# TensorE's entry into the recurrent stage and the channel mixer, and the order of the first up-projection blocks

### What is the reference?

```python
h = layer_norm(x, ln_in_g, ln_in_b)
p = h @ w_in                                # attention and RWKV columns
# att = windowed attention(p); rw_out = RWKV-7 scan(p)
m = concatenate([att, rw_out], -1) @ w_out
h = layer_norm(ALPHA * h + m, ln1_g, ln1_b)
up = h @ w_up                               # 2 * 5632 columns
ext = concatenate([conv_prev, up], axis=1)
c = conv_b + sum(ext[:, i:i + T] * conv_w[i] for i in range(3))
gate, val = c[..., :D_FF], c[..., D_FF:]
h = layer_norm(ALPHA * h + (gelu(gate) * val) @ w_down, ln2_g, ln2_b)
```

### What does the change do?

TensorE no longer waits for the end of the stage before in two places: ahead of each recurrent stage and ahead of the channel mixer. What remains are waits on the data that it reads, on the weights and on PSUM banks. In the channel mixer all three engines go by a new order: the first column block (columns 0 to 353 of h1T, of the halo and of the part from DRAM) of up tiles 0 to 5 comes first, then the remaining blocks, tile by tile. The halo copy into h1T moves from the channel mixer's start to the start of the last output stage, with an event of its own. ScalarE and VectorE still wait for the end of the stage before.

```diff
+FIRST = 6
+def up_order(g):
+    ahead = [(ft, 0) for ft in range(FIRST)] if g == 0 else []
+    return ahead + [(ft, ci) for ft in range(44 * g, 44 * g + 44) for ci in range(3) if (ft, ci) not in ahead]
...
 pe_program, recurrent stage:
-            begin(prev)
             ringA, ringT, ringB, ringR, ringP, ringX = (RINGS[(x, gi)] for x in "ATBRPX")
             for t_ in range(3):
                 for w in s.need("pe", *[("hT", gi, n, q) for (_, _, _, n) in tiles_of(segs) for q in (2, 3)]):
...
 pe_program, channel mixer:
-        begin(prev)
         ring = RINGS["ffn"]
         for g in range(2):
-            for ft in range(44 * g, 44 * g + 44):
+            for ft, ci in up_order(g):
+                c0, n = YCH[ci]
                 wt = wsl[SLOT[("up", ft)]]
-                for w in s.need("pe", ("ld", "up", ft)):
+                pb, free = ring.take(("up", ft, ci))
+                for w in s.need("pe", ("ld", "up", ft), *([("h1_ld",), ("h1_head",)] if ci == 0 else [("h1w", NG - 1, 15), ("h1_fix",)]), *free):
                     pe.wait_ge(*w)
-                for ci, (c0, n) in enumerate(YCH):
-                    pb, free = ring.take(("up", ft, ci))
-                    for w in s.need("pe", ("h1w", NG - 1, 15), *([("h1_ld",), ("h1_fix",)] if ci == 0 else [("h1_fix",)]), *free):
-                        pe.wait_ge(*w)
...
 act_program, channel mixer:
-            for j in range(22 * g, 22 * g + 22):
-                for ci in range(3):
-                    affine(2 * j, ci)
-                for ci, (c0, n) in enumerate(YCH):
-                    affine(2 * j + 1, ci)
+            for ft, ci in up_order(g):
+                affine(ft, ci)
+                if ft % 2 == 1:
+                    j, n = ft // 2, YCH[ci][1]
...
 dve_program, output stage:
+            if gi == NG - 1:
+                dve.tensor_copy(h1T[:, :, 0:2], h1halo[:]).then_inc(*s.inc("dve_done", ("h1_head",)))
...
 dve_program, channel mixer:
-        dve.memset(h1T[:, :, 1026:1028], 0.0)
-        dve.tensor_copy(h1T[:, :, 0:2], h1halo[:]).then_inc(*s.inc("dve_done", ("h1_fix",)))
+        dve.memset(h1T[:, :, 1026:1028], 0.0).then_inc(*s.inc("dve_done", ("h1_fix",)))
         for g in range(2):
-            for ft in range(44 * g, 44 * g + 44):
+            for ft, ci in up_order(g):
```

More of the change, by code:

```diff
@@ L834, in pe_program @@
             prev = ("out", gi)
-        begin(prev)
         ring = RINGS["ffn"]
         for g in range(2):
-            for ft in range(44 * g, 44 * g + 44):
+            for ft, ci in up_order(g):
+                c0, n = YCH[ci]
                 wt = wsl[SLOT[("up", ft)]]
-                for w in s.need("pe", ("ld", "up", ft)):
+                pb, free = ring.take(("up", ft, ci))
+                for w in s.need("pe", ("ld", "up", ft), *([("h1_ld",), ("h1_head",)] if ci == 0 else [("h1w", NG - 1, 15), ("h1_fix",)]), *free):
                     pe.wait_ge(*w)
-                for ci, (c0, n) in enumerate(YCH):
-                    pb, free = ring.take(("up", ft, ci))
-                    for w in s.need("pe", ("h1w", NG - 1, 15), *([("h1_ld",), ("h1_fix",)] if ci == 0 else [("h1_fix",)]), *free):
-                        pe.wait_ge(*w)
-                    for kc in range(16):
-                        r_ = mm(pb[:, 0:n + 2], wt[:, kc, :], h1T[:, kc, c0:c0 + n + 2], kc == 0, kc == 15)
-                    r_.then_inc(*s.inc("pe_done", ("up", ft, ci), ("used", "up", ft)))
+                for kc in range(16):
+                    r_ = mm(pb[:, 0:n + 2], wt[:, kc, :], h1T[:, kc, c0:c0 + n + 2], kc == 0, kc == 15)
+                r_.then_inc(*s.inc("pe_done", ("up", ft, ci), ("used", "up", ft)))
             for f in range(16):
@@ L1767, in dve_program @@
         dve.memset(onesD[:], 1.0 / D)
-        dve.memset(h1T[:, :, 1026:1028], 0.0)
-        dve.tensor_copy(h1T[:, :, 0:2], h1halo[:]).then_inc(*s.inc("dve_done", ("h1_fix",)))
+        dve.memset(h1T[:, :, 1026:1028], 0.0).then_inc(*s.inc("dve_done", ("h1_fix",)))
         for g in range(2):
-            for ft in range(44 * g, 44 * g + 44):
+            for ft, ci in up_order(g):
                 j = ft // 2
[L1773 to L1781, removed]
-                        dve.wait_ge(*w)
-                    dve.scalar_tensor_tensor(acc[:, 0:n], pb[:, 1:1 + n], cvw[:, ft, 1:2], acc[:, 0:n], ALU.mult, ALU.add).then_inc(*s.inc("dve_done", ("cv1", ft, ci)))
-                    for w in s.need("dve", ("cv1", ft, ci), *([("cvs", ft)] if ci == 2 else [])):
-                        dve.wait_ge(*w)
[L1786 to L1792, removed]
@@ new lines, in dve_program @@
+                c0, n = YCH[ci]
+                pb = ring.at(("up", ft, ci))
+                acc = accs[(ft % 2) * 3 + ci]
+                if ci == 2:
+                    for w in s.need("dve", ("up", ft, ci)):
+                        dve.wait_ge(*w)
+                    dve.tensor_copy(pb[:, 322:324], cvs[:, ft, :])
+                    dve.tensor_copy(cvo[:, :, ft, :], pb[:, 320:388].rearrange("p (a b) -> p a b", b=34)[:, :, 0:2]).then_inc(*s.inc("dve_done", ("cvs", ft)))
+                for w in s.need("dve", ("up", ft, ci), ("cv2", ft, ci)):
+                    dve.wait_ge(*w)
@@ new lines, in dve_program @@
+                dve.scalar_tensor_tensor(acc[:, 0:n], pb[:, 1:1 + n], cvw[:, ft, 1:2], acc[:, 0:n], ALU.mult, ALU.add).then_inc(*s.inc("dve_done", ("cv1", ft, ci)))
+                for w in s.need("dve", ("cv1", ft, ci), *([("cvs", ft)] if ci == 2 else [])):
+                    dve.wait_ge(*w)
+                dve.scalar_tensor_tensor(acc[:, 0:n], pb[:, 0:n], cvw[:, ft, 0:1], acc[:, 0:n], ALU.mult, ALU.add).then_inc(
+                    *s.inc("dve_done", ("cv0", ft, ci), ("rd", ("up", ft, ci))))
@@ L1793, in dve_program @@
+                if ft % 2 == 1:
+                    for w in s.need("dve", ("gelu", j, ci), ("cv0", ft, ci), *([("dn", 0, 15, 2)] if g == 1 else [])):
+                        dve.wait_ge(*w)
+                    dve.tensor_tensor(actT[:, j - 22 * g, c0:c0 + n], accs[ci][:, 0:n], acc[:, 0:n], ALU.mult).then_inc(
+                        *s.inc("dve_done", ("prod", j, ci), ("actT", g, j - 22 * g, ci)))
             for f in range(16):
```

### Where does the old version spend its time?

The page is one execution under the profiler, slowest core; times in us unless marked ns, Lnnn a source line. Parts: engine busy times, 40 slices in busy tenths (PEclk is TensorE's granted clock), DMA queues, the critical chain, the costliest instruction groups (busy, mean ns, idle before and its releaser), DMA issues.

```text
span 3044.2 us, 69602 instructions; the slowest of 8 cores (3020.2 to 3044.2 us)
## 1 busy us (share of the span) xinstructions
PE 2350.1 (77%) x27737; PEld 1470.2 (48%) x27737; DVE 1596.6 (52%) x3989; ACT 1092.8 (36%) x2193; POOL 185.7 (6%) x355
## 2 busy tenths in 40 slices
PE   1687645877358878748688776669999999999993
PEld 0455533555234445423244444336666666666662
DVE  3456433555345665636466665356666115666447
ACT  3344333454242444423334553143333003333215
POOL 0000001000001000001000000000000010000000
PEclk9776556777569778759798786779999999999997
DMA  4333515432365212107442220454443454443442
GB/s 106 64 58 51 92 52 101 72 56 45 82 113 104 43 30 44 23 22 145 99 78 40 40 36 9 88 100 71 76 74 58 72 87 79 72 75 66 66 67 114
DMA packets 68557, 210.86 MB, mean 69 GB/s; under 512 B 12912, under 2 KB 18384, under 8 KB 66160
## 3 DMA queue, kind: packets, MB, share of 16 engines
q0 software_dynamic: 50448, 172.58, 33.5%
q1 hardware_dynamic: 17792, 33.84, 3.4%
HBM read 367.21 MB, written 11.74 MB: 124 GB/s over the span
## 4 chain that ended last, share of the span: by engine, by line
PE 66%; DVE 13%; ACT 8%; issue 6%; DMA 6%; SPq 1%; DVEq 0%; ACTq 0%; POOLq 0%
PE pb L391 54%; PE pb L392 12%; DMA wsl<-w_out 2%; DMA wsl<-w_att 2%; DMA wsl<-w_rw 1%; DVE hT L1294 1%; ACT Pb L1134 1%; DVE st L1303 1%; DVE R L1831 1%; DVE R L1752 1%; DVE Tb L1501 1%; ACT Lb L989 1%; DVE mx L1642 1%; ACT Wb L989 1%; ACT xnb L902 1%
## 5 line engine op out<-in xcount | busy, mean ns | idle before, releaser
L391 PE MATMUL pb<-h1T,wsl 128*128 128x354 bf16 (+1 forms) x4224 | 637.7, 313 | 24.8 <-DVE h1T L1769 24.8
L391 PE MATMUL pb<-hT,wsl 128*128 128x512 bf16 (+3 forms) x2576 | 513.2, 355 | 117.8 <-DMA wsl<-w_att 30.6
L391 PEld LDWEIGHTS pb<-h1T,wsl 128*128 128x128 bf16 x4224 | 409.0, 97 | 253.0 <-issue 24.9
L391 PEld LDWEIGHTS pb<-hT,wsl 128*128 128x128 bf16 x2576 | 207.0, 107 | 357.2 <-issue 217.5
L1240 ACT ACTIVATE acc<-pb,cvb,cvw 128x352 f32<-128x352 f32 (+1 forms) x264 | 171.1, 648 | 574.2 <-PE pb L391 400.4
L391 PE MATMUL pb<-actT,wsl 128*128 128x352 bf16 (+1 forms) x2112 | 316.0, 312 | 0.0
L391 PEld LDWEIGHTS pb<-actT,wsl 128*128 128x128 bf16 x2112 | 204.6, 97 | 111.1
L1783 DVE SCALAR_TENSOR_TENSOR acc<-pb,cvw,acc 128x352 f32<-128x352 f32 (+1 forms) x264 | 154.4, 585 | 188.9 <-ACT acc L1240 186.3
L391 PE MATMUL pb<-mixT,wsl 128*128 128x512 bf16 (+2 forms) x1024 | 142.2, 303 | 72.4 <-DMA wsl<-w_out 51.5
L1786 DVE SCALAR_TENSOR_TENSOR acc<-pb,cvw,acc 128x352 f32<-128x352 f32 (+1 forms) x264 | 154.3, 585 | 28.3 <-DVE acc L1783 0.9
L1528 DVE TENSOR_TENSOR stmp<-pb,S_p 128x128 f32<-128x128 f32 x128 | 37.2, 291 | 243.9 <-PE pb L392 233.1
(11 more groups left out here) (284 smaller groups left out, 3707.7 us busy)
## 6 DMA issues: line engine op xcount, KB each, us to landing
wsl<-w_rw POOLq DMA_DIRECT2D x108, 512.0 KB, 5.4
wsl<-w_up POOLq DMA_DIRECT2D x88, 512.0 KB, 5.8
wsl<-w_out POOLq DMA_DIRECT2D x48, 512.0 KB, 6.8
wsl<-w_dn POOLq DMA_DIRECT2D x64, 352.0 KB, 5.1
wsl<-w_att POOLq DMA_DIRECT2D x40, 512.0 KB, 7.0
xt<-xseq SPq DMA_DIRECT2D x16, 1024.0 KB, 7.0
y_main<-R SPq DMA_DIRECT2D x16, 512.0 KB, 2.7
h_d<-mixT SPq DMA_DIRECT2D x1, 2048.0 KB, 9.2
```

The lines of the kernel that those rows point to most:

```text
L391: return pe.matmul(out, lhsT, rhs, start=start, stop=stop)
```

### How long did it take before?

| | |
|---|---|
| median of 3 runs | 3050.17 us (3038.14 to 3211.66) |
| profiled execution | 3045.9 us, span of its slowest core 3044.2 us |
| spans of the 8 cores | 3020.2 to 3044.2 us, granted clock 0.821 to 0.826 |
| PE busy | 2350.1 us (77%) |
| DVE busy | 1596.6 us (52%) |
| ACT busy | 1092.8 us (36%) |

### What did the forecast say?

TensorE was taken to bound the channel mixer, idling at three borders during LN1. Gains of 16.5 + 9 + 5.5 + 0.5 = 31.5 us off 3045 to 3050 us gave 3017 us, range 3001 to 3036.

### What happened to the run time?

The kernel now needs 0.86% less time.

| | before | after |
|---|---|---|
| median | 3047.83 us (5 runs) | 3019.42 us (5 runs) |
| profiled execution, its longest span | 3045.9 us, 3044.2 us | 3021.23 us, 3019.6 us |
| mean span of the 8 cores | 3035.3 us | 3010.8 us |

The ratio of the times is 0.9914 with a 95% interval of 0.989 to 0.9937, so 26 us less, between 19 and 33. Each kernel now and then has an execution some per cent longer with a lower granted clock on one die (3212 us here); the ratios leave those out.

A forecast was written before the change was run, and what follows sets the result against it.

The forecast's parts named there:

- That the tails are on the path: At three borders TensorE idles 24.77, 10.30 and 22.15 us behind LN1; tails stay as long, matmuls go under them.
- Channel mixer, put at 16 us and perhaps 2 more: Ahead of the channel mixer: six blocks fit into 24.77 us idle, gaining 16 us, perhaps 2 more from the slow start.
- The price of a block: Channel mixer: one block of an up tile takes TensorE 2.67 us, so six take 16 us.
- the slow start: Channel mixer: first block after idle time took about 5.0 us; hiding it would gain perhaps 2 us more.
- The backlog does not stall TensorE: Channel mixer: ScalarE and VectorE find six blocks waiting, but with two more banks their drain stays ahead of TensorE.
- The feared case: Mixer backlog holds PSUM banks, giving back 16 us; early weight loads delay recurrent stages some 25 us; near 3060 us.
- Third and fourth recurrent stages, 5.5 and 9 us: Two projection tiles run ahead under LN1's tail at each stage's entry, gaining about 5.5 us and 9 us.
- The fourth group's mechanism: Fourth recurrent stage: two tiles and weight load under the tail; third tile awaits a PSUM bank, starting some 2 us after.
- The third group's term: Third recurrent stage: less to hide than in the fourth, a gain of about 5.5 us.
- The first two groups, 0.5 us: First two recurrent stages: a gain of about 0.5 us together.
- the recurrent term: Third and fourth recurrent stages together: gains of 5.5 us and 9 us from projection tiles run ahead.

### Why was the prediction right, and where its sizes were off?

The prediction was 3017 us (3001 to 3036), 31.5 us less; measured were 3019.42 us and 26 us less (19 to 33). That the time came within 2.4 us is in part luck: the gain was put 5.5 us too high, and 3017 us belongs to a start at 3048.5 us where 3019.42 belongs to one near 3046.

**The main cause** is matmul work moved into time in which TensorE only waited for LN1. Measured over the eight cores, the stretch from VectorE's entry into the channel mixer to the first block of up tile 6 (in either order, 18 column blocks belong to the up tiles before it) fell from 45.9 to 30.9 us, and with three blocks ahead instead of six it was 38.5 us. Behind that block all profiled kernels took the same 960.4 us to the end. With the mixer's part alone the kernel took 0.9945 of the time, with the recurrent part alone 0.995. Their gains, 17 and 15 us, add up to 32 us where the whole change brought 26; the intervals (some 7 to 8 us to either side) allow that. The mean span of the cores scatters less than the slowest core's time. Over the executions that remain in the two ratios of the parts it was 3032.8 us before (17 executions), 3016.7 with the mixer's part alone (7) and 3019.9 with the recurrent part alone (11); with both it was 3005.8 (4). The parts are 16.1 and 12.9 us there, 29.0 together, and the whole change is 27.0: they add up within 2 us.

**That the tails are on the path: right.** Before the change TensorE stood idle for 24.77 us ahead of the mixer and 10.30 and 22.15 us ahead of the third and fourth recurrent stages, because its program had it wait there for the end of the stage before. What moved under the tails came off the end.

**Channel mixer, put at 16 us and perhaps 2 more (16.5 in the sum): 15.0 us.** Two sizes were off. The price of a block was read off the second block after the idle time, 2.67 us, while the clock was still rising. Stretches of the kernel before (us, PE busy with the count of its matmuls, granted clock, DMA share, GB/s):

```profile
2038.00:2041.00 3.00, 3.00 (x11) 0.50 0.02 5
2041.00:2044.00 3.00, 3.00 (x14) 0.62 0.00 0
2044.00:2047.00 3.00, 3.00 (x22) 1.00 0.00 0
2065.00:2300.00 235.00, 235.00 (x1566) 1.00 0.42 75
```

At the full level (1.00, 2.4 GHz) 235.00 us hold 1566 matmuls, 150 ns each, so a block of 16 takes 2.40 us and six take 14.4. The Trainium skill, "TensorE: Matmul & The Clock Gate", section "Back-to-back issue gap", gives N / 2.4 + 2.5 ns for one isolated matmul at that clock, an estimate of 150.0 ns for N = 354, and says that the formula comes out too high for a stream of matmuls at large N. This trace, a stream with 150 ns each, agrees with the formula and shows nothing lower.

And the slow start was not saved but paid again. Behind the rest of the idle time the clock after the change is low once more:

```profile
2023.00:2029.00 6.00, 0.18 (x1) 0.68 0.03 6
2029.00:2032.00 3.00, 3.00 (x11) 0.50 0.03 5
2032.00:2035.00 3.00, 3.00 (x21) 1.00 0.00 0
```

In sum: 18 blocks at 2.40 us are 43.2, and 45.9 us were measured, 2.7 for the slow start; 12 blocks are 28.8, and 30.9 us were measured, 2.1 for it (in either, 0.2 to 0.3 us of this pass between VectorE's entry and the first matmul). 14.4 and 0.6 us make the 15.0.

**The backlog does not stall TensorE: right.** The feared case was that ScalarE and VectorE hold the banks. TensorE ran 304.69 us in one piece after its last wait, to the end of the first half's up tiles, and with the six blocks first but not under the tail the stretch took 45.8 us, as before the change.

**Third and fourth recurrent stages, 5.5 and 9 us: about 3 and 6 us kept.** Two projection tiles were to run ahead of each stage's entry. By mean over the profiled executions with and without such tiles ahead (four and two, eight cores each), the first LoRA matmul (the first product with the low-rank weights) came 3.8 us earlier after VectorE's entry in the third group (39.4 to 35.6) and 9.3 us earlier in the fourth (43.1 to 33.8); the stages as a whole were 3.2 us shorter (466.4 to 463.2) and 6.3 us (466.8 to 460.5). The fourth group's mechanism was as forecast: two tiles and the refills under the tail, the third behind a bank, which starts 2.0 us after VectorE's entry (1468.41 against 1466.46 us) where some 2 were expected. (By the prediction's own times, going on at 1475 instead of 1485.02 us, the gain would be 10 us and not 9.) The third group's term was too large: about 5.5 us, given as "less to hide" without a working, so which part of it was wrong is not on record. What the runs show is a late start. TensorE is free when its transposes of the stage's input end, but it started the first tile ahead 5.16 us after them (5.19 in the fourth group). The profile names other releasers there, which the code does not wait for; what it does wait for is the transposed input in hT, and ScalarE copies that out of PSUM until about 1448.9 us, 4.4 of the 5.19 us in the fourth group (timeline of ScalarE in the kernel after):

```profile
1441.78 7.15 ACT L893 ACTIVATE hT<-pb,vec 128x128 bf16<-128x128 f32 x20
```

It is so in both groups on all eight cores of the four kernels with tiles ahead: ScalarE's last copy ends 4.4 to 4.5 us after the transposes, and the first tile starts 0.3 to 0.8 us behind it; that remainder stays unexplained. VectorE's share of the copies is done 1.5 to 1.8 us after the transposes, so it is ScalarE's share that holds the tiles up. In the short tail of the third group, 10.30 us of idle time, that half is lost; in the long one of the fourth it costs nothing, since the third tile waits for its bank anyway.

Of the 9.3 us the fourth group gives back about 3; 2.4 of them lie in one stretch of its solve (46.3 us by mean with tiles ahead, 43.9 without), whose length goes with the granted clock (last section). Why the clock is lower there more often with tiles ahead is open; no run here tells.

**The first two groups, 0.5 us:** not to be told from the scatter. From VectorE's entry into the first recurrent stage to its entry into the second it took 394.0 us before, 393.0 after, and 393.9 and 394.3 with the mixer's or the recurrent part alone.

So 14.4 + 0.6 us in the mixer and 3.2 + 6.3 us in the recurrent stages, 24.5 us together. The two profiled executions' mean span fell by 24.5 us too, but that the figures are equal is chance: by the mean spans given above (17 and 4 executions) it fell by 27.0 us, and the times fell by 26, so some 2 us are not placed. The mechanism was right; the recurrent term was sized at 14.5 us and gave 9.5.

### What carries over to other kernels?

Here the wait for all engines at a stage's border was paid by the engine that bounds the next stage. Ask which of its work needs only data that were there long before, and how many output banks it has to run ahead. The gain was the number of pieces that fit, each at the price of the steady state (2.40 us a block), and not the idle time that is seen (24.77 us): price a piece where the clock is full, and do not count the slow start as saved while idle time remains (behind the rest of 6 to 9 us it was paid again). A releaser that the profile names may not be what the code waits for; read the wait list beside it, since that sets when work ahead can start.

### What was not expected of the hardware?

The same piece of the fourth group's recurrent stage (from the tenth to the eleventh LoRA matmul after VectorE's entry) takes one of three lengths, and each goes with a granted clock: over the 48 cores of the six profiled executions 41.5 to 41.6 us at 0.88, 44.0 to 44.4 at 0.81 to 0.85, and 47.2 to 47.8 at 0.75 to 0.79. One core of the kernel after, and two of the kernel before (columns as above):

```profile
1671.60:1719.10 47.50, 34.04 (x497) 0.78 0.16 28
```

```profile
1676.70:1718.30 41.60, 29.90 (x494) 0.88 0.21 37
```

```profile
1679.40:1723.90 44.50, 33.86 (x503) 0.81 0.17 30
```

Over all executions with tiles ahead, 21 of 32 cores had more than 47 us there; without, 1 of 16. So a stretch that a change does not touch can differ by 3 us between two profiles; that the tiles ahead cause it is suggested by these counts and not shown. And behind a rest of 6.34 us of idle time the first matmuls ran at a granted clock of 0.50 (1.2 GHz) just as behind 24.77 us, at a price of 2.1 and 2.7 us.
